# Reordered opening of a hybrid encoder layer: root, row sums, weight splits and small vector steps

**Trace summary.** One profiled execution on the slowest core, in us unless ns is written; L12 is line 12 of the kernel. 1 busy time (PEld: TensorE's weight loads), 2 busy tenths in 40 slices (PEclk: granted clock), 3 DMA queues, 4 the chain that ended last, 5 costly groups with the idle time before them and its releaser, 6 DMA issues.

```text
span 1019.0 us, 18553 instructions
## 1 busy us (share of the span) xinstructions
PE 997.3 (98%) x6946; PEld 868.5 (85%) x6946; DVE 750.7 (74%) x1039; ACT 504.4 (49%) x690; POOL 232.5 (23%) x191
## 2 busy tenths in 40 slices
PE   8999999999999999999999989999999999999997
PEld 6779999999888888786677767878999999988887
DVE  5777868877787868779899994566778877783334
ACT  5545444455332134578977973465444444433221
POOL 0024454443112301102100000202435535200100
PEclk8999999999999999999999999999999999999999
DMA  9557667674788836421221202235676776652322
GB/s 352 212 170 197 172 204 202 161 210 147 254 291 283 309 103 240 145 83 62 63 84 43 84 23 83 83 115 134 177 189 179 208 184 176 205 178 92 104 83 84
DMA packets 63190, 162.21 MB, mean 159 GB/s; under 512 B 5440, under 2 KB 7760, under 8 KB 63008
## 3 DMA queue, kind: packets, MB, share of 16 engines
q1 hardware_dynamic: 44720, 110.79, 30.6%
q0 software_dynamic: 18416, 50.68, 20.4%
HBM read 159.36 MB, written 2.10 MB: 158 GB/s over the span
## 4 chain that ended last, share of the span: by engine, by line
PE 90%; DVE 4%; ACT 3%; issue 2%; DMA 1%; SPq 0%; DVEq 0%; ACTq 0%
PE psum L1882 16%; PE psum L1884 15%; PE psum L1883 15%; PE psum L1954 12%; PE psum L1956 12%; PE psum L1955 12%; PE psum L2212 1%; PE psum L2249 1%; PE psum L2255 1%; PE psum L2183 1%; PE psum L2184 1%; PE psum L2185 1%; DMA x<-xt 1%; PE psum L2269 1%; PE psum L2100 1%
## 5 line engine op out<-in xcount | busy, mean ns | idle before, releaser
L580 ACT ACTIVATE whi<-raw 128x1024 fp32r<-128x1024 f32 x92 | 97.2, 1058 | 224.9 <-PE psum L1884 214.6
L1101 DVE TENSOR_TENSOR wlo<-raw,whi 128x1024 fp32r<-128x1024 f32 x94 | 118.0, 1256 | 120.8 <-ACT whi L580 120.5
L1884 PE MATMUL psum<-ghi,wlo 128*128 128x512 f32 (+2 forms) x384 | 143.7, 374 | 0.0
L1883 PE MATMUL psum<-glo,whi 128*128 128x512 f32 (+2 forms) x384 | 143.4, 373 | 0.0
L1882 PE MATMUL psum<-ghi,whi 128*128 128x512 f32 (+2 forms) x384 | 143.0, 372 | 0.0
L1882 PE MATMUL psum<-hhi,whi 128*128 128x512 f32 x320 | 131.0, 409 | 2.5 <-DVE wlo L1101 1.3
L1884 PE MATMUL psum<-hhi,wlo 128*128 128x512 f32 x320 | 125.1, 391 | 0.0
L1883 PE MATMUL psum<-hlo,whi 128*128 128x512 f32 x320 | 124.9, 390 | 0.0
L1954 PE MATMUL psum<-forms,whi 128*128 128x256 f32 x432 | 121.0, 280 | 0.0
L1955 PE MATMUL psum<-forms,whi 128*128 128x256 f32 x432 | 120.5, 279 | 0.0
L1956 PE MATMUL psum<-forms,wlo 128*128 128x256 f32 x432 | 120.5, 279 | 0.0
(11 more groups left out here) (266 smaller groups left out, 2353.4 us busy)
## 6 DMA issues: line engine op xcount, KB each, us to landing
raw<-wu SPq DMA_DIRECT2D x96, 512.0 KB, 3.4
ada<-wada POOLq DMA_DIRECT2D x56, 512.0 KB, 5.0
sraw_a<-ws SPq DMA_DIRECT2D x36, 512.0 KB, 6.2
raw<-ws SPq DMA_DIRECT2D x36, 512.0 KB, 6.3
sraw_b<-ws SPq DMA_DIRECT2D x36, 256.0 KB, 4.1
sraw_a<-ws POOLq DMA_DIRECT2D x18, 512.0 KB, 6.1
raw<-ws POOLq DMA_DIRECT2D x18, 512.0 KB, 5.9
early<-wada SPq DMA_DIRECT2D x16, 512.0 KB, 15.2
```

What stands on the lines that cost most here:

```text
L580: nc.scalar.activation(whi[:, slot, :], raw[:, slot, :], ACT.Copy).then_inc(hi_done, 1)
L1101: nc.vector.tensor_tensor(wlo[:, slot, :], raw[:, slot, :], whi[:, slot, :], ALU.subtract).then_inc(lo_done, 1)
L1883: nc.tensor.matmul(dst, a, rlo, start=False, stop=False)
L1884: return nc.tensor.matmul(dst, b, rhi, start=False, stop=stop)
```

**Starting point.**

| what | value |
|---|---|
| time, median of 3 runs | 1022.04 us (1020.4 to 1023.01) |
| the profiled execution: time, span in the trace | 1020.66 us, 1019.0 us |
| TensorE matmuls busy | 997.3 us, 98% of the span |
| VectorE, ScalarE, GpSimd busy | 750.7, 504.4, 232.5 us |
| chain that ended last, by engine | PE 90%, DVE 4%, ACT 3%, issue 2%, DMA 1% |
| mean granted TensorE clock | 0.996 of full speed |

**Task.**

```python
mod = jax.nn.silu(c) @ w_ada[l] + b_ada[l]            # 9 x 1024 columns
sh1, sc1, g1, sh2, sc2, g2, sh3, sc3, g3 = jnp.split(mod, N_MOD, axis=-1)
h = modulate(rms_norm(x, ffn1_norm[l]), sh1, sc1)     # h * (1 + sc1) + sh1
x = x + 0.5 * g1[:, None, :] * swiglu(h, ffn1_w1[l], ffn1_w3[l], ffn1_w2[l])
...
# then: norm, w_in, HGRN2 and RG-LRU mixers, w_out, a second half-FFN, a final norm
```

**Modification.** The same instructions are issued, but for the number of `keep_busy` matmuls (17 instead of 9 behind the norm sums), in another order on three engines. ScalarE takes the square root ahead of the first copy of rows and the table load ahead of the first two weight splits. VectorE makes the lower parts of weight units 0 and 1 behind the first scaled tiles, and the ten steps of `bound_values` behind the whole opening. TensorE sums quarter 0 before it multiplies quarter 1, takes the first tiles unit by unit in another order, and sums quarter 2 behind twelve (unit, tile) steps instead of six.

```diff
--- before.py
+++ after.py
@@ -813,22 +813,22 @@
                 first_square(d)
             nc.scalar.preload_act_table(ACT.Sqrt)
             act.wait_ge(ones_set, 2)
+            root(0)
             rows_copy(0)
-            root(0)
+            nc.scalar.preload_act_table(ACT.Silu)
             hi(0, 0)
             hi(0, 1)
-            nc.scalar.preload_act_table(ACT.Silu)
-            rows_copy(1)
             first_h(0)
             first_h(1)
             h_copy(0, 0)
+            rows_copy(1)
             h_copy(0, 1)
             hi_extra(0)
             hi_extra(1)
             first_h(2)
             first_h(3)
+            h_copy(0, 2)
             rows_copy(2)
-            h_copy(0, 2)
             h_copy(0, 3)
             act.wait_ge(c_loaded, 16)
             nc.scalar.activation(csr0[:], csr0[:], ACT.Silu).then_inc(csr_done, 1)
@@ -1506,6 +1506,9 @@
                 step(nc.vector.tensor_scalar(sp4, q_, 4.0, None, ALU.mult))
                 step(nc.vector.tensor_scalar(half_b, vec("ba", 0, 16), 0.5, None, ALU.mult))
                 step(nc.vector.tensor_scalar(half_gain, vec("hg_norm"), 0.5, None, ALU.mult))
+
+            def bound_values():
+
                 step(nc.vector.tensor_tensor(t8, lb_e[:, 0:8], lb_e[:, 8:16], ALU.add))
                 step(nc.vector.reciprocal(t8, t8))
                 step(nc.vector.tensor_tensor(lb_e[:, 0:8], lb_e[:, 0:8], t8, ALU.mult))
@@ -1520,10 +1523,8 @@
             small_powers()
             add_first_squares(0)
             add_first_squares(1)
+            rms_inverse(0, rms_done, rinv_done)
             small_values()
-            rms_inverse(0, rms_done, rinv_done)
-            lo(0, 0)
-            lo(0, 1)
             rows_add(0)
             for q in range(BLOCKS):
                 block_columns(q)
@@ -1531,16 +1532,21 @@
                     dve.wait_ge(rb_done, 1)
                 first_tmp(2 * q)
                 first_tmp(2 * q + 1)
+                if q == 0:
+                    lo(0, 0)
                 first_lower(2 * q)
                 if q == 0:
                     rows_add(1)
+                    lo(0, 1)
+                if q == 1:
+                    lower_extra(0)
                 first_lower(2 * q + 1)
                 if q == 1:
                     rows_add(2)
-                if q in (0, 1):
-                    lower_extra(q)
+                    lower_extra(1)
                 if q == 2:
                     late_rows()
+            bound_values()
             ffn_up(0)
             ffn_down(0)
 
@@ -2136,27 +2142,28 @@
             keep_busy(7, 3)
             first_norm_sums(1)
             block_rows(0, 0)
-            keep_busy(7, 2)
             norm_rb(0)
             block_rows(0, 1)
             keep_busy(3, 3)
             block_sums(0)
+            keep_busy(3, 9)
             block_rows(1, 0)
             block_rows(1, 1)
-            keep_busy(3, 4)
             first_unit(0, range(0, 1))
             block_sums(1)
-            first_unit(0, range(1, 2))
-            first_unit(1, range(0, 2))
+            first_unit(1, range(0, 1))
+            for u in range(2):
+                first_unit(u, range(1, 2))
+            keep_busy(3, 5)
+            for u in range(2):
+                first_unit(u, range(2, 3))
             block_rows(2, 0)
             block_rows(2, 1)
-            first_unit(2, range(0, 2))
+            first_unit(2, range(0, 3))
+            for u in range(3):
+                first_unit(u, range(3, 4))
             block_sums(2)
-            first_unit(0, range(2, 4))
-            first_unit(1, range(2, 4))
-            first_unit(3, range(0, 2))
-            first_unit(2, range(2, 4))
-            first_unit(3, range(2, 4))
+            first_unit(3, range(0, 4))
             for u in range(4):
                 first_unit(u, range(4, 6))
             for u in range(4):
```

**After the run.** Run time stayed within half a per cent, up by 0.47%.

| kernel | median | lowest to highest | ratio to the kernel before, 95% interval |
|---|---|---|---|
| before | 1022.55 us (10 runs) | 1020.3 to 1026.7 | |
| changed | 1026.62 us (10 runs) | 1024.5 to 1030.09 | 1.0047 [1.0033, 1.0061] |

The changed kernel is slower by 4.07 us. The profiled execution took 1026.26 us, with a span of 1024.6 us (before 1020.66 and 1019.0) and a mean granted clock of 0.996, as before.

What follows compares the result with a forecast made beforehand. TensorE was taken to bound the stretch from 26.62 to 54.32 us. No early gain, tile 6 4.5 us later and 0.5 us counted for the clock led to 1027.0 us, range 1023.5 to 1031.0, chance of slower 0.72.

Steps and rivals of the forecast that it cites:

- The opening brings nothing: Before the first weight product: scaled tiles start about 1 us sooner, but that product stays near 26.6 us, no gain.
- the nine filling matmuls: Idle-filling TensorE matmuls before the first weight product, put at 2.3 us, at 1.16 us for four.
- The sum of quarter 2 is late and everything behind it waits: Sum after twelve steps starts at 40.4 us, not 34.39; tile 6 ready at 52.2; TensorE, through at 49.6, idles 2.6 us.
- The length of the chain, 11.8 us: From quarter 2's sum, VectorE: 4.3 us to quarter 3's late rows, 6.7 to tile 6's lower part, then 0.7.
- The clock: Idle stretch ahead of tile 6 may lower the granted clock for some microseconds, losing 1 to 3 us more; 0.5 counted.
- My 4.5 us for this landmark: Tile 6, begun at about 47.8 us before, comes at 52.3, 4.5 us later; the later chain only follows it.
- The named way to the other side: Filling matmuls and waits overlap better, quarter 2's sum starts 2.5 us sooner than 40.4: 1024.5 us; within 0.3% had chance 0.24.

**Why the prediction was right, and where its terms were off.**

The main cause of the 4.07 us is the place of one piece of TensorE's program. The modulation columns come in four quarters, each for two tiles, and a (unit, tile) step is the three products of one weight unit with one tile, 0.7 us. The sum of quarter 2's rows (0.95 us) was moved behind twelve such steps instead of six, and started at 37.88 us instead of 34.39. The lower part of tile 6 comes behind that sum in a row on other engines: shift and scale, tiles 4 and 5, the four late rows of quarter 3 on VectorE (4.7 us), tile 6. TensorE had only twelve steps (8.4 us) beside that chain of about 12 us and waited 0.39 us for tile 4 and 2.23 us for tile 6. With that sum put back five steps earlier, and all else of the change kept, the kernel took 1023.66 us, a ratio of 1.0012 [0.9995, 1.0029] to the kernel before; with the late sum put alone into the kernel before it took 1025.65 us, a ratio of 1.0046 [1.0022, 1.007], against 1.0047 [1.0033, 1.0061] for the whole change.

The forecast of 1027.0 us was right in its direction and its mechanism, and the closeness of its number to 1026.62 is in good part luck, as the points on the start of the sum and on the clock show. Below, the landmark is the product behind the last wait of the opening (0.86 us, for a weight split), at 54.32 us before and 58.37 us after.

Point by point:

- **The opening brings nothing.** Forecast: the first scaled tiles start about 1 us sooner, the filling matmuls and both halves of quarter 1 take that up, and the first weight product stays near 26.6 us. Measured: the sum of quarter 0, which feeds those tiles, started at 18.21 us instead of 22.36, and the first weight product at 24.78. The term was mis-sized by about 3 us, and by the clock, not by the order. The trace before had a granted clock of 0.50 from 14.2 to 21 us, where the root's spread took 2.08 us and half a quarter's rows 1.93; in the changed kernel's trace it was 1.00 and they took 1.16 and 1.06. From the second norm sum to the sum of quarter 0 it is 8.74 us in the trace before. With the half clock for only about 3.4 us it is 7.49 us in the old order (the kernel with the late sum alone) and 6.56 in the new one (the changed kernel with eight filling matmuls less), and 4.99 us in the changed kernel, at full clock. So an estimate of the parts is 0.9 us for the order, as forecast, 2.8 for the clock and 0.4 because the norm sum itself began sooner.
- **What used up the early start.** What followed the sum of quarter 0 was longer than forecast, though not by the nine filling matmuls, which took 2.25 us where the forecast has 2.3 (the 1.16 us for four that it quotes would give 2.6): the load of the second half of quarter 1 landed only at 23.75 us, while the DMA engines were busy without a break until 38 us. So the conclusion of no gain held, for another reason: with the sum of quarter 2 put back the landmark came at 53.90 us, only 0.42 us before the kernel before, and the median did not fall. Behind the first product TensorE had nothing ready for a while either: with the five filling matmuls ahead of tile 2 left out it waited 1.03 us for that tile's lower part. That TensorE sums quarter 0 before it multiplies quarter 1 is no part of this gain: both kernels do, and only the nine filling matmuls between the two are new.
- **The sum of quarter 2 is late and everything behind it waits.** Forecast: start at 40.4 us, tile 6 ready at 52.2, TensorE idle for 2.6 us. Measured: 37.88, 50.00 and 2.23 us. The structure was right and the start was 2.5 us too late: 1.8 us from the opening above, and 0.7 us mostly because quarter 2's rows took 1.9 us instead of 2.4 and the waits came to about 0.5 us instead of 0.9. The length of the chain, 11.8 us by the rows of the kernel before, came out as 12.1.
- **Why VectorE could not take the late rows first.** In the changed kernel it idled 3.32 us, from 35.54 to 38.86 us, ahead of the sum. The four loads of quarter 3 landed at 34.0, 35.3, 36.6 and 37.8 us, and the vector that they are multiplied with was ready at 35.02, yet the late rows ran from 42.55 us: they stand behind tiles 4 and 5 in its program. The Trainium skill says in "PSUM — Partial Sum Buffer", section "Engine vs sequencer instructions", that the queues of ScalarE, VectorE and GpSimd are strictly first in, first out. The trace agrees: idle time of 3.32 us passed with ready work queued behind the one instruction that had to wait for TensorE. No run put the late rows ahead of tiles 4 and 5.
- **The clock.** Forecast: a fall behind the idle stretch could cost 1 to 3 us; I counted 0.5. In the profiled execution it fell to 0.50 from 51 to 54 us, and from tile 6 to the landmark it took 8.24 us instead of 6.64 to 6.65 in the three other traces with the late sum, all with the full clock there: a cost of 1.6 us. The landmark was 4.05 us late; in those three (the late sum alone, the change with eight filling matmuls in the wait, the change with eight filling matmuls less) it was 2.5 to 2.8 us late (56.85, 57.06, 57.11 us against 54.32). My 4.5 us for this landmark was meant without the clock. So it agrees with 4.05 by luck: a start of the sum that was 2.5 us too late stood in for a clock loss of 1.6 us and for 0.5 us that the chain took more. With eight filling matmuls put into the wait the clock stayed full in the trace, but the median was 1026.73 us, no better. The Trainium skill says in "TensorE: Matmul & The Clock Gate", section "What's actually happening", that the monitor behind the clock does not restart with the kernel, so that the moment of a transition varies from run to run. The traces fit that and do not prove it: kernels that do nearly the same up to a wait of 2.2 us showed 0.50 behind it in one trace and 1.00 in two.
- **The small vector steps.** The ten steps of `bound_values`, moved behind the opening, ran from 50.57 to 52.45 us, while VectorE's next work, on the gate of the feed-forward part, came at 54.75 us. They cost nothing, as the sum assumed by leaving them out.
- **The named way to the other side.** It was that the sum would start 2.5 us sooner than 40.4 us, for 1024.5 us and no change. It did start 2.5 us sooner, and the kernel was still slower by 4.07 us: its interval, 1.0033 to 1.0061, is above the 1.0024 that 1024.5 us would be. In the profiled execution the 2 us between them are the half clock's 1.6 us and the longer chain. The lowest of its ten runs was 1024.5 us, against 1020.3 for the kernel before.

What stays open: the late sum accounts for 2.5 to 2.8 us in traces with full clock, and for 3.0 (put back) to 3.6 us (added alone) in medians, out of 4.07. The remainder of about a microsecond is inside the intervals. It may be half-clock stretches at places that vary: the changed kernel's trace has one more between 595 and 605 us (0.71 and 0.95) that no other trace has. No run isolates it.

**What to carry to other kernels.**

When an order of work is changed to fill an engine's early waits, look for the small operation that feeds a long chain on other engines, here a 0.95 us sum that starts 12 us of VectorE and ScalarE work, and issue it as soon as its input is there; six steps of bulk work in front of it cost what they take, less the slack at its far end. With the late sum alone the sum moved by 3.92 us (38.31 against 34.39), tile 6 had been ready 1.7 us before TensorE wanted it, and TensorE waited 2.21 us. A bottleneck engine that shows as 98% busy can still be the one that starts the chain it will later wait for. Price a stretch at the clock level that it will run at: durations read from a half-clock stretch are nearly double, and the stretch need not recur.

**What the runs showed of the hardware.**

- The granted clock of 0.50 near 14 us came and went between kernels whose work up to there is nearly the same. The waits of TensorE ahead of the second norm sum, at 13 us, were 0.79 us before and 0.65 us in the changed kernel. The first line is a stretch of the kernel before, the second the same stretch of the changed one:

```profile
17.00:21.00 4.00, 4.00 (x20) 0.50 1.03 409
```

```profile
17.00:21.00 4.00, 4.00 (x35) 1.00 1.04 410
```

- A wait of 2.2 us on TensorE was followed by the half clock in one of three traces that have it unfilled (at 50.13 us; not at 50.21 and 50.46). A single profile can so carry a loss of 1.6 us that the profile of a nearly equal kernel does not have.
